# Expert rows stored without the norm's factor, and the first item's rows gathered

## The edit

`xs` takes the residual rows `h` without the norm's factor, so ScalarE stores them as soon as a tile of `h` is there. The factor goes in per slot: a second column of scales beside the gates, applied in ScalarE's Silu, and folded into the gate for the other half. Item 0 is gathered like the others: its slot list comes from a product of its own (`first`), whose evacuation VectorE does between the operations of the ranking, and GpSimd issues gather 0 ahead of the other slots. VectorE's turn of item 0, two halves in two places before, is now one call in the place of the first half. The loads of the weights wait for the stored rows, and that of the second item's down-weights waits for gather 0.

```diff
 # SP, loads of a layer's first items
                 sp.wait_ge(S["spare_rows"], 16 * 2 * (NI - NE + SLOTS) * P // NM)
-                for j in range(2):
-                    load_up(NE * l + j, j)
-                    load_down(NE * l + j, j)
-                    if j == 0:
-                        sp.wait_ge(S["xs_stored"], 16 * TT * (l + 1))
+                sp.wait_ge(S["xs_stored"], 16 * TT * (l + 1))
+                load_up(NE * l, 0)
+                load_down(NE * l, 0)
+                load_up(NE * l + 1, 1)
+                sp.wait_ge(m["xg_in0"], 16)
+                load_down(NE * l + 1, 1)
                 load_up(NE * l + 2, 2)
                 await_filled(sp, first[f"route{l}"])
                 load_down(NE * l + 2, 2)
-                sp.wait_ge(m["xt_filled"], 2)
                 sp.wait_ge(m["xg_in1"], 16)
                 load_up(NE * l + 3, 3)
 # GpSimd, gathers
+                taken(pool, first[f"first{l}"])
+                pool.wait_ge(S["xs_stored"], 16 * TT * (l + 1))
+                gather(0, 0)
                 pool.wait_ge(S["slots_ready"], l + 1)
-                pool.wait_ge(S["xs_stored"], 16 * TT * (l + 1))
                 gather(0, 1)
                 gather(0, 2)
 # TensorE, entry of the experts
-                pe.wait_ge(S["xs_rows"], TT * (l + 1))
-                fill_wait(unused, memory_keys, 1)
+                u = first[f"first{l}"]
+                claim(pe, u)
                 pe.wait_ge(S["first_ready"], l + 1)
-                def first_rows(b, k0, k1):
-                    for k in range(k0, k1):
-                        for t in range(TT):
-                            ins = pe.matmul(banks[b][:, k * P:(k + 1) * P], xn[:, t, (4 * b + k) * P:(4 * b + k + 1) * P],
-                                            first1h[:, t, :], start=(t == 0), stop=(t == TT - 1))
-                    if k1 == 4:
-                        ins.then_inc(m["xt_filled"], 1)
-                first_rows(0, 0, 4)
-                first_rows(1, 0, 2)
+                for t in range(TT):
+                    ins = pe.matmul(bank(u)[:, 0:1], first1h[:, t, :], tokf[:, t:t + 1], start=(t == 0), stop=(t == TT - 1))
+                fill(ins, u)
+                fill_wait(3, memory_keys, 4)
                 u = first[f"idx{l}"]
 ...
-                first_rows(1, 2, 4)
+                fill_wait(3, memory_keys, 1)
 ...
+                turn(0, 0)
                 first_up()
                 turn(0, 1)
 # ScalarE
+                    if "ffn" in name:
+                        act.dma_start(xs[int(name[-1])][t * P:(t + 1) * P, :], h[:, t, :]).then_inc(S["xs_stored"], 16)
 ...
-                act.wait_ge(S["rstd_ready"], 3 * l + 2)
-                for t in range(TT + 1):
-                    if t < TT:
-                        act.activation(xn[:, t, :], h[:, t, :], ACT.Copy,
-                                       scale=rstd[:, NORMS[f"ffn_norm{l}"], t:t + 1]).then_inc(S["xs_rows"], 1)
-                    if t > 0:
-                        act.wait_ge(S["xs_rows"], TT * l + t)
-                        act.dma_start(xs[l][(t - 1) * P:t * P, :], xn[:, t - 1, :]).then_inc(S["xs_stored"], 16)
 ...
-                    act.activation(silu[j % 2], banks[2 + j % 2][:, 0:FF], ACT.Silu).then_inc(m["silu_ready"], 1)
+                    act.activation(silu[j % 2], banks[2 + j % 2][:, 0:FF], ACT.Silu, scale=scale_of(q, j, 1)).then_inc(m["silu_ready"], 1)
 # VectorE, entry of the experts
                 v(tt(xbase, c3(cum)[:, :, 0], c3(more)[:, :, 0], ALU.subtract))
+                u = first[f"first{l}"]
+                await_filled(dve, u)
+                v(ts(slots[:, 0:1], bank(u)[:, 0:1], float(2 * T), None, ALU.add))
+                evac(ts(slots[0:1, 0:1], slots[0:1, 0:1], T - 1, None, ALU.min), u)
 ...
                 v(tt(item1h, item1h.bitcast(F32), last(tokf[:, :], NI), ALU.mult), "onehots_ready")
-                turn(0, 0, 0)
+                turn(0, 0)
                 v(dve.tensor_reduce(top, lg[:, :, 0, :], AX.X, ALU.max))
 ...
-                evac(ts(slots[:, :], bank(u)[:, 0:NI], float(2 * T), None, ALU.add), u)
+                evac(ts(slots[:, 1:NI], bank(u)[:, 1:NI], float(2 * T), None, ALU.add), u)
                 taken(dve, u)
-                v(ts(slots[0:1, :], slots[0:1, :], T - 1, None, ALU.min))
+                v(ts(slots[0:1, 1:NI], slots[0:1, 1:NI], T - 1, None, ALU.min))
                 dve.nop().then_inc(S["slots_ready"], 1)
-                turn(0, 0, 1)
 ...
+                row_rstd = rstd[:, NORMS[f"ffn_norm{l}"], :]
+                v(tt(gate[:, :, :], gate[:, :, :], mid(row_rstd, 2), ALU.mult))
+                v(tt(item_scale[:, :, 1, :], mid(iof[:, 0:NI], 8), last(itemf, NI), ALU.is_equal))
                 gates = gate[:, :, :].rearrange("p j t -> p (j t)")
-                v(tt(item_gate, item_gate, last(gates, NI), ALU.mult), "onehots_ready")
+                v(tt(item_scale[:, :, 0, :], item_scale[:, :, 1, :], last(gates, NI), ALU.mult))
+                for j in range(2):
+                    half = item_scale[:, TT * j:TT * (j + 1), 1, :]
+                    ins = tt(half, half, last(row_rstd, NI), ALU.mult)
+                v(ins, "onehots_ready")
 ...
```

More of the change, by code:

```diff
@@ L51, in moe @@
     def moe(l):
-        return [(f"ffn_norm{l}", 8), (f"route{l}", 1), (f"logits{l}", 1), (f"rank{l}", 1), (f"idx{l}", 1, (7,)), (f"gslot{l}", 1, (7,))]
+        return [(f"ffn_norm{l}", 8), (f"route{l}", 1), (f"logits{l}", 1), (f"rank{l}", 1), (f"first{l}", 1, (7,)), (f"idx{l}", 1, (7,)), (f"gslot{l}", 1, (7,))]
     G, O = (1, 2, 3, 4), (5, 6, 7, 0)
@@ L322, in v3 @@
             return buf[:, lo:hi].rearrange("p (a b) -> p a b", a=a)
-        xn = v3(E[0], 4)
         s5T = v3(E[0], G)
@@ L445, in program @@
         xmx, xnm, xsum, xrec = st[:, 0:16], st[:, 16:32], st[:, 32:48], st[:, 48:64]
-        item_gates = st[:, 232:236]
         wsN = v3(wsT, 4)
@@ L491, in program, with scale_of @@
         half_ = E4[:, 1920:1924]
-        item_gate = v3(E4, 8, 1536, 1536 + 8 * NI)
+        item_scale = E4[:, 3072:3072 + 16 * NI].rearrange("p (n a i) -> p n a i", n=8, a=2)
+        slot_scales = v3(sm, 2, 520, 520 + 2 * NI)
+        item_scales = v3(st, 2, 232, 232 + 8)
+        def scale_of(q, j, a):
+            return slot_scales[:, a, j:j + 1] if isinstance(q, int) else item_scales[:, a, j % 4:j % 4 + 1]
         LATE = 3
-        slot_of_row, tile_row, late_tok, gslot = [
-            sm[:, lo:lo + n] for lo, n in ((592, 4 * LATE), (604, 4), (611, LATE), (616, NI))]
+        slot_of_row, tile_row, late_tok = [
+            sm[:, lo:lo + n] for lo, n in ((592, 4 * LATE), (604, 4), (611, LATE))]
         nquad, late_from, past = E4[:, 296:297], E4[:, 297:298], E4[:, 304:312]
@@ L677, in gather @@
                     if not isinstance(q, int):
-                        pool.tensor_copy(item_gates[:, j:j + 1], gslot[:, bass.ds(q * SLOTS + j, 1)])
+                        pool.tensor_copy(item_scales[:, :, j:j + 1], slot_scales[:, :, bass.ds(q * SLOTS + j, 1)])
                     pool.tensor_copy(idx[:, par:par + 1], slots[:, bass.ds(q * SLOTS + j, 1)]).then_inc(m["idx_ready"], 1)
-                    wait_alone(m["idx_ready"], q * SLOTS + j)
+                    wait_alone(m["idx_ready"], q * SLOTS + (j + 1))
                     pool.indirect_dma_start(xg[par], None, xs[l],
@@ L1118, in slot_gates @@
                     for n in range(2 * TT):
-                        ins = pe.matmul(bank(u)[:, 0:NI], slot1h[:, n, :].bitcast(F32), item_gate[:, n, :], start=(n == 0),
+                        ins = pe.matmul(bank(u)[:, 0:2 * NI], slot1h[:, n, :].bitcast(F32),
+                                        item_scale[:, n, :, :].rearrange("p a i -> p (a i)"), start=(n == 0),
                                         stop=(n == 2 * TT - 1))
@@ L1130, in turn @@
                     par = j % 2
-                    pe.wait_ge(m[f"xg_in{par}"], q * (8 * SLOTS) + 16 * (j // 2 + par))
+                    pe.wait_ge(m[f"xg_in{par}"], q * (8 * SLOTS) + 16 * (j // 2 + 1))
                     later(m["xt_ready"], q * (2 * SLOTS) + 2 * j)
@@ L2344, in experts @@
                 v(tt(gate[:, 1, :], gate[:, 0, :], dexp, ALU.mult))
-                v(tt(item_gate, mid(iof[:, 0:NI], 8), last(itemf, NI), ALU.is_equal))
+                row_rstd = rstd[:, NORMS[f"ffn_norm{l}"], :]
+                v(tt(gate[:, :, :], gate[:, :, :], mid(row_rstd, 2), ALU.mult))
+                v(tt(item_scale[:, :, 1, :], mid(iof[:, 0:NI], 8), last(itemf, NI), ALU.is_equal))
                 gates = gate[:, :, :].rearrange("p j t -> p (j t)")
-                v(tt(item_gate, item_gate, last(gates, NI), ALU.mult), "onehots_ready")
+                v(tt(item_scale[:, :, 0, :], item_scale[:, :, 1, :], last(gates, NI), ALU.mult))
[3 more added lines that the diff above has]
+                v(ins, "onehots_ready")
                 v(dve.tensor_copy(c3(epx), last(iof[0:1, 0:NE], NX)))
@@ L2372, in experts @@
```

(5 more changed lines are left out.)

## What the kernel has to compute

```python
def rmsnorm(x, g):
    y = xf * lax.rsqrt(jnp.mean(xf * xf, axis=-1, keepdims=True) + EPS)
    return (y * g.astype(jnp.float32)).astype(x.dtype)

def hier_moe(xn, w_grp, b_grp, w_exp, b_exp, w1, w3, w2):
    t = xn.reshape(-1, dm)
    ...                                  # group by argmax, the 2 best of its 4 experts
    gate = jnp.sum(jax.nn.one_hot(eid, N_EXPERTS) * w_tok[..., None], axis=1)
    hid = jax.nn.silu(jnp.einsum('td,edf->tef', t, w1)) * jnp.einsum('td,edf->tef', t, w3)
    hid = hid * gate[..., None].astype(hid.dtype)
    y = hid.reshape(t.shape[0], N_EXPERTS * EXP_FF) @ w2.reshape(N_EXPERTS * EXP_FF, dm)
```

## Baseline

| | before |
|---|---|
| median of 3 runs | 1170.39 us (1168.61 to 1176.48) |
| the profiled execution's own time | 1176.74 us |
| its span | 1174.9 us |
| PE busy | 1141.5 us (97%) |
| DVE busy | 699.6 us (60%) |
| ACT busy | 610.4 us (52%) |
| POOL busy | 376.0 us (32%) |
| chain that ended last, by engine | PE 81%, DVE 9%, DMA 5%, ACT 3%, issue 1% |
| granted TensorE clock | 0.99 |
| HBM traffic | 191.31 MB read, 32.51 MB written |

### One profiled run, no edit

The page is one execution under the profiler, slowest core; times in us unless marked ns, Lnnn a source line. Parts: engine busy times, 40 slices in busy tenths (PEclk is TensorE's granted clock), DMA queues, the critical chain, the costliest instruction groups (busy, mean ns, idle before and its releaser), DMA issues.

```text
span 1174.9 us, 15456 instructions
## 1 busy us (share of the span) xinstructions
PE 1141.5 (97%) x5270; PEld 857.1 (73%) x5270; DVE 699.6 (60%) x1255; ACT 610.4 (52%) x1185; POOL 376.0 (32%) x343
## 2 busy tenths in 40 slices
PE   9998999999999899999999999989999998999998
PEld 5467875788778567777878887778887786677776
DVE  5896444322332788888644992672223318888886
ACT  2553156355633377777625364453465423777773
POOL 1033440564222021112536664253342130211114
PEclk9998899999999999999999999999999999999999
DMA  9524031378101999997722130011311008999968
GB/s 375 216 109 104 10 117 72 110 277 329 72 1 36 367 405 393 385 392 263 168 89 78 72 130 14 1 72 73 143 72 72 1 1 349 396 399 394 385 236 187
DMA packets 35411, 216.35 MB, mean 184 GB/s; under 512 B 9499, under 2 KB 9627, under 8 KB 23296
## 3 DMA queue, kind: packets, MB, share of 16 engines
q1 hardware_dynamic: 23024, 181.02, 39.8%
q0 software_dynamic: 9888, 27.17, 8.0%
q10 hardware_dynamic: 2432, 7.29, 1.6%
HBM read 191.31 MB, written 32.51 MB: 191 GB/s over the span
## 4 chain that ended last, share of the span: by engine, by line
PE 81%; DVE 9%; DMA 5%; ACT 3%; issue 1%; SPq 0%; DVEq 0%; POOL 0%; POOLq 0%; ACTq 0%
PE bank L814 39%; PE bank L1191 8%; PE bank L1162 8%; PE bank L1157 6%; DMA E<-in_xt 2%; PE bank L1015 2%; PE bank L1037 2%; DMA E<-xs,idx 2%; PE bank L1214 2%; PE bank L787 1%; PE bank L976 1%; PE bank L919 1%; DVE E2r L2405 1%; DVE E L2063 1%; DVE E L2061 1%
## 5 line engine op out<-in xcount | busy, mean ns | idle before, releaser
L643 POOL TENSOR_TENSOR wlo<-W,whi 128x512 fp32r<-128x512 f32 x176 | 256.4, 1467 | 426.5 <-ACT whi L1421 424.7
L1421 ACT ACTIVATE whi<-W 128x512 fp32r<-128x512 f32 x176 | 108.5, 631 | 240.5 <-PE bank L814 236.5
L814 PE MATMUL bank<-whi,xTr 128*128 128x512 f32 x480 | 193.8, 404 | 0.9 <-ACT E L1911 0.6
L814 PE MATMUL bank<-wlo,xTr 128*128 128x512 f32 x416 | 163.1, 392 | 0.0
L814 PEld LDWEIGHTS bank<-whi,xTr 128*128 128x128 f32 x480 | 91.0, 190 | 21.9 <-POOL wlo L643 1.7
L814 PE MATMUL bank<-whi,E4r 128*128 128x512 f32 x256 | 99.7, 390 | 0.0
L1162 PE MATMUL bank<-E4r,E1r 128*128 128x512 f32 x360 | 98.8, 423 | 0.0
L814 PEld LDWEIGHTS bank<-wlo,xTr 128*128 128x128 f32 x416 | 78.9, 190 | 16.7 <-issue 1.2
L2013 DVE TENSOR_TENSOR h<-bank,h 128x512 f32<-128x512 f32 x32 | 21.8, 692 | 115.0 <-PE bank L814 115.0
L1162 PEld LDWEIGHTS bank<-E4r,E1r 128*128 128x128 f32 x360 | 67.6, 188 | 26.9 <-issue 13.4
L1191 PE MATMUL bank<-whi,E2r 128*128 128x512 f32 x240 | 83.0, 407 | 2.3 <-DVE E2r L2405 0.6
(11 more groups left out here) (488 smaller groups left out, 2453.0 us busy)
## 6 DMA issues: line engine op xcount, KB each, us to landing
W<-in_panels SPq DMA_DIRECT2D x25, 2048.0 KB, 8.5
W<-in_up SPq DMA_DIRECT2D x16, 2048.0 KB, 14.1
E<-in_up SPq DMA_DIRECT2D x16, 2048.0 KB, 14.9
E<-in_down SPq DMA_DIRECT2D x16, 1024.0 KB, 15.3
xT<-in_down SPq DMA_DIRECT2D x16, 1024.0 KB, 16.2
ybuf<-E SPq DMA_DIRECT2D x26, 512.0 KB, 10.2
ybuf<-memV POOLq DMA_DIRECT2D x12, 1024.0 KB, 22.5
h<-in_x SPq DMA_DIRECT2D x8, 512.0 KB, 12.9
```

What stands on the lines that cost most here:

```text
L643: pool.tensor_tensor(wlo[s_ % RING][:, :], slot(name)[:, block_of(name, k), :], whi[s_ % RING][:, :].bitcast(F32), ALU.subtract).then_inc( ...
L814: ins = pe.matmul(bank(u + t)[:, :], a, b, start=(k == 0 and n == 0), stop=(k == KT - 1 and n == 2))
L1421: act.activation(whi[s_ % RING][:, :], slot(name)[:, block_of(name, k), :], ACT.Copy).then_inc(S["w_hi"], 1)
```

## Measured

The kernel needs nearly the same time, 0.49% more.

| | before | changed |
|---|---|---|
| median of 20 runs each | 1171.22 us (1165.06 to 1177.65) | 1175.80 us (1171.78 to 1186.13) |
| ratio to before | | 1.0049, 95% interval 1.0027 to 1.0070 |
| the profiled execution's own time | 1176.74 us | 1171.78 us |
| its span | 1174.9 us | 1169.6 us |
| PE busy | 1141.5 us | 1131.1 us |

The account below looks back on a forecast made before the run. TensorE sets the end, but a serial chain bounds each expert stage's entry: 7.7 us later in layer 0, up to 16 us over both layers, less an estimated 2 us each, plus 12 us: 1182.5 us, range 1172 to 1193.

Parts of the forecast that it names:

- The direction and the place: Expert-stage entries: VectorE's turn of item 0, kept ahead of the other slots, waits for gather 0's landing; slower, 12 us.
- the size of gather 0's flight: Entry of layer 0: item 0's gather starts near 393 us, takes the old 10.07 us and lands near 403.
- rows 7.7 us late: Entry of layer 0: two gathers in series land item 1's rows near 418 us, not 410.36, plus 7.7 us.
- The discount of 2 us a layer for emptier queues: Both layers' gathers: weight loads start later and pause for gather 0, so less traffic, an estimated 2 us off each layer.
- The other side named in the forecast: Both layers: gathers land in about 5 us, item 1's rows arrive before 408 us, time 1164 us; no separate chance given.
- That the up-product's end is not what item 1 waits for: Expert-stage entry: the first up-product fills part of the gap, but item 1 does not wait for its end; no size.

## Review

### Why the time came out as it did

The main cause of the measured +0.49% is that the first item's rows are gathered, with the order of turns and loads that goes with it. The forecast was 1182.5 us, 12 us above before; measured were 1175.80, 4.6 us above by the medians and 5.7 by the ratio. By one trace of each kernel, the two entries of the expert stages are longer by as much: from the first transpose to the first down-product 2.66 us (44.57 for 41.91) and 3.33 us (45.89 for 42.56), 6.0 us in all. That sum is 8.4 us of later issue of item 1's gather, less 3.8 us of shorter flight, and 1.3 us more behind the rows, where the clock fell in layer 1. With the rows stored without the factor but item 0's rows still formed by products, the kernel took 1171.60 us where before took 1173.74, ratio 0.9974 (0.9943 to 1.0004), and its entries were 0.57 and 0.77 us shorter. So the first half of the change is neutral or a little good, and the second half costs all.

- The direction and the place were right. The forecast said that VectorE's turn of item 0, left ahead of the slots of the other items, would hold up item 1's gather. It does: the gather is issued 26.86 us from the first transpose, not 22.70. With that turn moved behind the slots the issue went back to 23.03, and the entries became 1.45 and 2.72 us shorter than in the changed kernel, 4.2 of the 6.0 us, by one trace each (the medians, 1.0028 of before with an interval of 0.9998 to 1.0059, don't tell it from the changed kernel).
- The step that failed is the size of gather 0's flight: it was put at the old 10.07 us, and it took 5.2 (5.8 in layer 1). The forecast had the turn wait for that landing, until about 405 us in the old count, 27.4 us from the first transpose. In fact the rows had landed by 21.3 (21.8), before TensorE came to their transposes, behind the slot product (1.03 us) and fillers (0.96 us), and the turn was through at 24.0. The issue of item 1's gather was therefore 4.2 us late, where the forecast had rows 7.7 us late: 2.7 us in which VectorE waits for the transposes, 0.6 for the second half of the turn, now in the same place, and 0.9 for item 0's own slots and the wait for their product.
- The measured time lies within the stated range, at less than half of the forecast distance from before. That is in part luck: the delay was put 3.5 us a layer too long, and the fallen clock, which was not forecast, made up 1.5 us of it.
- The flights differ because of what is on the queues. Gather 0 flew when the first 5 MB of weights were nearly through (the DMA engines' busy share was 1.01 from 384 to 386 us, 0.81 in the next two and 0.10 in the two after); gather 1 flew 8.48 us beside 4.2 MB that gather 0's landing had released (10.07 us beside 6.3 MB before). With those loads held back it flew 4.13 us; issued 3.8 us earlier among them it flew 10.87, and so most of what the earlier issue won was lost again. The discount of 2 us a layer for emptier queues was about right for gather 1 (1.6 and 2.2 us), and far too small for gather 0.
- The Trainium skill says in "DMA: Bandwidth & Descriptors", section "Queues, rings and completion order", that a DMA engine alternates between the queues it has work for, a packet at a time. The flights of 4.1 to 4.3 us with the loads held back and 8.5 to 10.9 us beside loads agree that the gather shares the engines with them; no run here shows the order of the packets.
- Left out of the forecast: VectorE's own work behind the slots (gates and scales) comes late with them. In the changed kernel it ended 0.25 and 0.43 us before item 1's transposed rows were there, so a faster gather alone could win no more than that. With the loads held until gather 1 had landed, item 1's transposes came 1.5 us earlier and TensorE then waited 2.37 us for VectorE; the third item's weights came late as well, and the kernel took 1183.35 us.
- The other side named in the forecast, both gathers in 5 us and 1164 us, came half true: gather 0 did it, and by landing early it let loose the loads that kept gather 1 from it. The price of 1164 us was too good: before, TensorE's waits for item 1's rows were 1.06 and 1.72 us, 2.8 us in all, and the up-product ahead of them did not start earlier. With the turn moved and the loads held until gather 1 had landed, gather 1 took 4.3 us too. But the up-product started 24 us from the first transpose where it was 22.8 before, TensorE waited 0.71 us for VectorE behind the transposes, and the entries only tie with those of before (42.26 and 42.23 us). The kernel took 1.0032 of before (1.0004 to 1.0060), so even then nothing was won.
- That the up-product's end is not what item 1 waits for held in the changed kernel: TensorE stood 2.14 and 2.32 us idle behind it.
- Not forecast at all: in layer 1 the granted clock fell right behind that idle stretch, and six products took 4.30 us in place of 2.84, 1.46 us on the path. With the turn moved the wait was 1.07 us and they were at full clock there, and the gain in layer 1 was larger by about that, 2.72 against 1.45 us.

### What to carry to other kernels

A gather that lands early can still cost: look at what its landing releases, and whether the next, needed gather then flies among it. When a step comes to be fed by a transfer, find its place in the program order of every engine that touches it, and put behind it nothing that another transfer waits for. Look for the second engine that the late step holds up: a wait that is taken away shows the next one. A transfer's flight is no constant to be copied from one issue to another: the same gather took 4.1 us with the weight loads held back and 10.9 us beside them.

### What the runs showed of the hardware

In the traces the granted clock fell for short stretches in the entry of layer 0 of all four kernels that gather item 0: the changed one, with the turn moved, with the loads held, and with both (in layer 1 of all but the one with the turn moved alone). It fell in no entry of the two that form item 0 by products, before and the kernel with only its rows stored without the factor. In the trace of the changed kernel the windows view has, in layer 0, where one-column products and fillers stand in place of 64 products:

```profile
382.00:384.00 2.00, 2.00 (x5) 0.98 (x5) 1.46 (x9) 0.00 (x0) 0.32 (x2) 0.64 1.06 451
384.00:386.00 2.00, 2.00 (x4) 0.72 (x3) 1.73 (x9) 0.00 (x0) 0.96 (x1) 0.50 1.01 434
386.00:388.00 2.00, 1.46 (x5) 0.42 (x3) 1.75 (x3) 0.00 (x0) 0.00 (x0) 1.00 0.81 332
```

0.50 is the lower of the two levels, 1.2 of 2.4 GHz, though TensorE counts as busy throughout: fillers were running, after a wait of 1.62 us and a product with one column. There it cost nothing, as VectorE was the one to wait for; with the loads held it fell for 6 us, from 391 to 397 us, and gather 1 was issued 0.83 us later than in the changed kernel. In layer 1 the changed kernel lost the clock at another place, on the path.

The mean granted clock goes with the time of a run: of the 34 runs of before, 1166.16 us went with 1.000 and 1179.83 us with 0.986. A straight line through these runs, an estimate, has 1.06 us for each 0.001. The kernels that gather item 0 had 0.980 to 0.996 in all their runs; before had 0.986 to 1.000, and the kernel with only its rows stored without the factor 0.990 to 1.000.

So a part of the ratios can be clock. Averaged over its runs, it was 0.9926 in before, 0.9892 in the changed kernel and 0.9870 with the turn moved and the loads held. The falls seen in the two entries come to 3.4 us of lost clock in either trace, which is 0.003 of the mean. For the changed kernel that is nearly the whole difference from before, so its clock elsewhere was much the same. With the turn moved and the loads held 0.0027 is left over, by the line 2.9 us, outside the entries. The kernel with only its rows stored without the factor had 0.9941, by the line 1.6 us in its favour, about half of what it gained. Whether these remainders are chance or come from the edits was not tried.
